# dt columns in plain fp32 among the z units, and the hi part of the first expert query's weights made in gaps of the cross attention

### What does this kernel compute?

```python
for i in range(DEPTH):                                   # DEPTH = 2
    hn = rmsnorm(x, norm_mix[i])
    proj = hn @ w_in[i]                                  # 1024 x 6672
    q, k, v, s5_u, ssd_z, ssd_xbc, ssd_dt, gates = _split_in_proj(proj)   # ssd_dt: 16 columns
    branch_a = sliding_window_attention(q, k, v, attn_sinks[i]) @ w_attn_out[i]
    ys5 = jax.nn.gelu(s5_mixer(s5_u, ...))
    branch_b = (ys5 @ s5_glu_a[i]) * jax.nn.sigmoid(ys5 @ s5_glu_b[i])
    branch_c = ssd_mixer(ssd_z, ssd_xbc, ssd_dt, ...) @ w_ssd_out[i]      # dt = softplus(ssd_dt + bias)
    x = x + merged @ w_o[i]
    x = x + memory_cross_attention(rmsnorm(x, ...), rmsnorm(mem, ...), xa_wq[i], xa_wkv[i], xa_wo[i])
    x = x + peer_ffn(rmsnorm(x, ...), peer_wq[i], ...)   # 8 heads, 16 experts of 16384 for each token and head
```

### Which lines change?

- The dt columns are multiplied from `hT32` and the fp32 weights in `par`, without the split in hi and lo: 16 plain fp32 matmuls in place of 32 of fp32r operands. They stand in TensorE's stream ahead of the second unit of the second z group, no longer behind the first transposes. Their bank is `M[0]`, not `M[5]`; the wait is for VectorE's fourth reading of the scan's inputs.
- VectorE adds the bias right behind h_lo, ahead of the convolution, and waits there for the dt product. The second addition, and the operations that made the split of the dt weights, are gone.
- The hi part of the weights of expert query 0 is made in two halves, one before and one behind the copy of the cross attention's query, and not behind its last probability copies. VectorE makes the lo part before it cuts the attention's output in two.

```diff
@@ -114,7 +114,6 @@
         w_hi, w_lo = sb("w_hi", [P, RING, UNIT], F32R), sb("w_lo", [P, RING, UNIT], F32R)
         h_hi, h_lo = sb("h_hi", [P, KT, SEQ], F32R), sb("h_lo", [P, KT, SEQ], F32R)
         b_hi, b_lo = sb("b_hi", [P, KT, SEQ], F32R), sb("b_lo", [P, KT, SEQ], F32R)
-        wdt = sb("wdt", [P, KT, 2, 16], F32R)
         arena = sb("arena", [P, SLOTS * ROW])
         gates = sb("gates", [P, 16 * SEQ])
         zs = sb("zs", [P, TT, D])
@@ -243,8 +242,8 @@
         max_ready, exp_ready, p_ready = sig("max_ready", 2), sig("exp_ready", 2), sig("p_ready", 2)
         pT_full, pT_ready = sig("pT_full", 6), sig("pT_ready", 6)
         o_full, oT_ready = sig("o_full", 2), sig("oT_ready", 2)
-        memT_in, hm_ready, wdt_ready = sig("memT_in", 16), sig("hm_ready", 1, 1), sig("wdt_ready", 1)
-        wdt_rounded = sig("wdt_rounded", 1)
+        dt_read = sig("dt_read", 1)
+        memT_in, hm_ready = sig("memT_in", 16), sig("hm_ready", 1, 1)
         memT_made, memT_out = sig("memT_made", 0), sig("memT_out", 0)
 
         s5_arg, s5_trig = sig("s5_arg", 1, 1), sig("s5_trig", 1, 1)
@@ -630,8 +629,23 @@
                 s5_outputs(2)
 
                 rows_N(lambda tt: job(J_Z + tt), U_Z, 4, 2, HALF, wT)
-                rows_N(lambda tt: job(J_Z + 2 + tt), U_Z + 4, 4, 2, HALF, wT,
-                       lambda v, tt: s5_outputs(3) if (v, tt) == (0, 0) else None)
+
+                def dt_product():
+
+                    pe.wait_ge(bu_read.sem, bu_read.at(L, 4))
+                    for tt in range(TT):
+                        for kt in range(KT):
+                            m = nc.tensor.matmul(M[0][:, tt * 16:(tt + 1) * 16], hT32[:, kt, tt * P:(tt + 1) * P],
+                                                 pr("wdt")[:, kt * 16:(kt + 1) * 16], start=(kt == 0), stop=(kt == KT - 1))
+                    m.then_inc(dt_full.sem, 1)
+
+                def among_z(v, tt):
+                    if (v, tt) == (0, 0):
+                        s5_outputs(3)
+                    if (v, tt) == (1, 0):
+                        dt_product()
+
+                rows_N(lambda tt: job(J_Z + 2 + tt), U_Z + 4, 4, 2, HALF, wT, among_z)
 
                 pe.wait_ge(p_ready.sem, p_ready.at(L, 1))
                 for G in range(KVH):
@@ -639,18 +653,6 @@
                         t = nc.tensor.transpose(M[2 + G][:, j * P:(j + 1) * P], sc0[:, 4 * G + j, :], ident)
                     t.then_inc(pT_full.sem, 1)
 
-                pe.wait_ge(ys5_pre.sem, ys5_pre.at(L, 4))
-                pe.wait_ge(wdt_ready.sem, wdt_ready.at(L, 1))
-                pe.wait_ge(h_split.sem, h_split.at(L, 1))
-                for tt in range(TT):
-                    for kt in range(KT):
-
-                        ts, out = slice(tt * P, (tt + 1) * P), M[5][:, tt * 32:(tt + 1) * 32]
-                        m = nc.tensor.matmul(out, h_hi[:, kt, ts], wdt[:, kt, :, :].rearrange("p a c -> p (a c)"),
-                                             start=(kt == 0), stop=False)
-                        m = nc.tensor.matmul(out[:, 0:16], h_lo[:, kt, ts], wdt[:, kt, 0, :], start=False,
-                                             stop=(kt == KT - 1))
-                m.then_inc(dt_full.sem, 1)
                 pe.wait_ge(pT_ready.sem, pT_ready.at(L, 2))
                 for G in range(KVH):
                     m = nc.tensor.matmul(M[4][64 * G:64 * G + 64, :], vN[:, 0, 64 * G:64 * G + 64],
@@ -658,12 +660,14 @@
                 m.then_inc(o_full.sem, 1)
 
                 pe.wait_ge(p_ready.sem, p_ready.at(L, 2))
+                pe.wait_ge(dt_read.sem, dt_read.at(L, 1))
                 for kb in range(TT):
                     for G in range(KVH):
                         for j in range(REP):
                             t = nc.tensor.transpose(M[2 * kb + G][:, j * P:(j + 1) * P],
                                                     sc1[:, 4 * G + j, kb * P:(kb + 1) * P], ident)
                         t.then_inc(pT_full.sem, 1)
+                pe.wait_ge(h_split.sem, h_split.at(L, 1))
                 for n in range(2):
                     columns_T(J_GAB + n, U_GAB + 2 * n, hT)
                 pe.wait_ge(pT_ready.sem, pT_ready.at(L, 6))
@@ -906,7 +910,6 @@
 
                 turns(0)
                 trig(0, lambda: evac(J_U, uT[:, 0:2, :]))
-                A(wdt[:, :, 0, :], pr("wdt").rearrange("p (k c) -> p k c", k=KT), ACT.Copy).then_inc(wdt_rounded.sem, 1)
                 turns(1)
                 evac(J_U + 1, uT[:, 2:4, :])
                 evac(J_Q, qT[:, 0:2, :], scale=HD ** -0.5)
@@ -1014,7 +1017,11 @@
                 weights_hi(U_XQ + 3)
                 norm_root(ms_ready.at(L, 3), 1)
                 norm_hi(lambda k: xT_full.at(L, 8 + k), pr("g_x"))
+                act.wait_ge(wq_in.sem, wq_in.at(L, 16))
+                act.wait_ge(unit_used.sem, unit_used.at(L, U_XQ + 1))
+                A(w_hi[:, 0, :], wq[:, 0, :], ACT.Copy)
                 evac(J_XQ, qxT)
+                A(w_hi[:, 1, :], wq[:, 1, :], ACT.Copy).then_inc(wq_hi.sem, 1)
                 for tt in range(TT):
                     act.wait_ge(mxx_ready.sem, mxx_ready.at(L, tt + 1))
                     for h in range(XH):
@@ -1086,8 +1093,6 @@
                         peer_weights(h, tt, True, convert)
 
 
-                act.wait_ge(unit_used.sem, unit_used.at(L, U_XO))
-                peer_hi(0)
                 norm_root(ms_ready.at(L, 4), 1)
                 norm_hi(lambda k: xT_full.at(L, 12 + k), None)
                 query_out(0)
@@ -1462,9 +1467,6 @@
                         i.then_inc(tmp_free.sem, 1)
                     dve.drain()
                     if c == 0:
-                        dve.wait_ge(wdt_rounded.sem, wdt_rounded.at(L, 1))
-                        TTn(wdt[:, :, 1, :], pr("wdt").rearrange("p (k c) -> p k c", k=KT),
-                            wdt[:, :, 0, :].bitcast(F32), ALU.subtract).then_inc(wdt_ready.sem, 1)
                         fractions(1)
                     for v in (rot_r, rot_i):
                         for b in range(4):
@@ -1489,6 +1491,9 @@
 
                 dve.wait_ge(h_rounded.sem, h_rounded.at(L, 1))
                 TTn(h_lo[:, :, :], hT32, h_hi[:, :, :].bitcast(F32), ALU.subtract).then_inc(h_split.sem, 1)
+                dve.wait_ge(dt_full.sem, dt_full.at(L, 1))
+                TTn(dts, M[0][:, 0:32].rearrange("p (t h) -> p t h", t=TT), bc(pr("dtb"), 1, [P, TT, 16]),
+                    ALU.add).then_inc(dt_read.sem, 1)
                 V.memset(xbcT[:, :, 0:3], 0.0)
                 cw = pr("convw").rearrange("p (c k) -> p c k", k=4)
                 for j in (J_X + 3, J_X + 4):
@@ -1518,12 +1523,6 @@
                 dve.wait_ge(ys5_gelu.sem, ys5_gelu.at(L, 1))
                 TTn(b_lo[:, 4:8, :], uT[:, :, :], b_hi[:, 4:8, :].bitcast(F32), ALU.subtract).then_inc(ys5_ready.sem, 1)
 
-                dve.wait_ge(dt_full.sem, dt_full.at(L, 1))
-                dt4 = M[5][:, 0:64].rearrange("p (t a h) -> p t a h", t=TT, a=2)
-                TTn(dts, dt4[:, :, 0, :], bc(pr("dtb"), 1, [P, TT, 16]), ALU.add)
-                dve.drain()
-                TTn(dts, dts, dt4[:, :, 1, :], ALU.add)
-                dve.drain()
                 TS(sp_d, dts, -1.0, None, ALU.mult)
                 dve.drain()
                 TTn(sp_a, sp_d, dts, ALU.max).then_inc(dt_arg.sem, 1)
@@ -1663,12 +1662,12 @@
                     dve.drain()
                     TTn(scx[:, tt, :, :], scx[:, tt, :, :], bc(sumx[:, tt, :], 2, [P, XH, SEQ]), ALU.mult).then_inc(
                         px_ready.sem, 1)
+                query_rest(L, 0)
                 for tt in range(TT):
                     dve.wait_ge(ox_full.sem, ox_full.at(L, tt + 1))
                     ts = slice(tt * P, (tt + 1) * P)
                     cut_in_two(b_hi[:, 0:2, ts], b_lo[:, 0:2, ts],
                                M[2 + tt][:, 0:2 * P].rearrange("p (j t) -> p j t", j=2)).then_inc(ox_ready.sem, 1)
-                query_rest(L, 0)
                 add_all(J_XO)
 
                 dve.wait_ge(gnat_in.sem, gnat_in.at(L, 16))
```

### What does the profiler show before the change?

One profiled execution on the slowest core, in us unless ns is written; L12 is line 12 of the kernel. 1 busy time (PEld: TensorE's weight loads), 2 busy tenths in 40 slices (PEclk: granted clock), 3 DMA queues, 4 the chain that ended last, 5 costly groups with the idle time before them and its releaser, 6 DMA issues.

```text
span 2172.8 us, 26301 instructions
## 1 busy us (share of the span) xinstructions
PE 1806.6 (83%) x7490; PEld 1095.8 (50%) x7490; DVE 1527.7 (70%) x3151; ACT 984.3 (45%) x2371; POOL 902.1 (42%) x646
## 2 busy tenths in 40 slices
PE   5999997488788788787889999874888888788886
PEld 5868996344244244332458699863343343343332
DVE  5895385676877876867758934846777777778765
ACT  5447443344444444444444464442444444444443
POOL 1016765134344444344410176832444444444462
PEclk9999999789999999999999999986999999999999
DMA  4334443199999999999933443514999999999997
GB/s 179 116 129 137 153 165 126 65 422 421 422 422 422 422 422 422 422 421 420 395 107 116 135 151 132 184 47 178 421 421 421 422 422 422 422 422 422 419 412 299
DMA packets 103429, 655.95 MB, mean 302 GB/s; under 512 B 11440, under 2 KB 11440, under 8 KB 35504
## 3 DMA queue, kind: packets, MB, share of 16 engines
q0 software_dynamic: 73728, 536.90, 59.5%
q1 hardware_dynamic: 29616, 117.98, 15.9%
HBM read 652.74 MB, written 2.10 MB: 301 GB/s over the span
## 4 chain that ended last, share of the span: by engine, by line
PE 19%; DVE 11%; DMA 11%; issue 3%; ACT 2%; DVEq 2%; POOL 2%; ACTq 0%; POOLq 0%
DMA arena<-in_table,idx 11%; PE psum L545 8%; PE psum L404 3%; DVE psum L1313 2%; PE psum L405 2%; PE psum L406 2%; POOL arena L352 1%; PE psum L403 1%; DVE arena L1504 1%; ACT gates L1064 1%; DVE xn L1117 1%; PE psum L416 1%; DVE arena L1471 0%; ACT small L1061 0%; PE psum L719 0%
## 5 line engine op out<-in xcount | busy, mean ns | idle before, releaser
L545 PE MATMUL psum<-arena,gates 128*128 128x512 f32 x2048 | 1004.1, 637 | 264.6 <-ACT gates L1064 263.9
L352 POOL DMA_INDIRECT arena<-in_table,idx x512 | 600.3, 1173 | 815.2 <-PE psum L545 602.9
L1313 DVE CUSTOM_DVE_ANT_0 psum<-arena,xn 128x1024 f32<-128x1024 f32 x512 | 631.7, 1234 | 290.1 <-DMA arena<-in_table,idx 258.0
L545 PEld LDWEIGHTS psum<-arena,gates 128*128 128x128 f32 x2048 | 387.3, 200 | 848.6 <-ACT gates L1064 485.4
L371 POOL TENSOR_TENSOR w_lo<-ring,w_hi 128x1024 fp32r<-128x1024 f32 x112 | 290.9, 2613 | 352.7 <-ACT w_hi L881 352.2
L1059 ACT ACTIVATE small<-small 128x1 f32<-128x1 f32 x512 | 102.7, 201 | 558.8 <-DVE small L1313 558.3
L404 PE MATMUL psum<-h_hi,w_hi 128*128 128x256 f32 x800 | 240.4, 300 | 3.0 <-DVE h_lo L1163 2.9
L405 PE MATMUL psum<-h_lo,w_hi 128*128 128x256 f32 x800 | 226.7, 283 | 0.0
L406 PE MATMUL psum<-h_hi,w_lo 128*128 128x256 f32 x800 | 226.6, 283 | 0.0
L1064 ACT ACTIVATE gates<-const,small 128x128 f32<-128x128 f32 x512 | 205.6, 402 | 36.4 <-issue 0.9
L881 ACT ACTIVATE w_hi<-ring 128x1024 fp32r<-128x1024 f32 x112 | 118.0, 1065 | 115.8 <-PE psum L406 93.1
(11 more groups left out here) (299 smaller groups left out, 2123.3 us busy)
## 6 DMA issues: line engine op xcount, KB each, us to landing
ring<-in_units SPq DMA_DIRECT2D x176, 512.0 KB, 3.5
zs<-in_wq SPq DMA_DIRECT2D x16, 1024.0 KB, 8.9
arena<-in_table,idx POOLq DMA_INDIRECT x512, 12.8
par<-in_par SPq DMA_DIRECT2D x2, 799.0 KB, 6.4
arena<-in_mem SPq DMA_DIRECT2D x1, 1024.0 KB, 6.5
x<-in_x SPq DMA_DIRECT2D x1, 1024.0 KB, 8.6
memT_scratch<-arena SPq DMA_DIRECT2D x1, 1024.0 KB, 5.0
uT<-in_g_ffn SPq DMA_DIRECT2D x2, 512.0 KB, 6.0
```

Source lines behind the costliest of these rows:

```text
L352: pool.indirect_dma_start(out=rows[:, k % SLOTS, :], out_offset=None, in_=table_d, in_offset=bass.IndirectOffsetOnAxis(ap=idx[:, tt, k:k + ...
L545: m = nc.tensor.matmul(M[2 * tt + half][:, :], diag[:, k % 4, :], rows[:, k % SLOTS, D + half * HALF:D + (half + 1) * HALF], start=(first ...
L1313: V.tensor_tensor_reduce(out=junk, in0=rows[:, s, 0:D], in1=xn[:, tt, :], scale=1.0, scalar=0.0, op0=ALU.mult, op1=ALU.add, accum_out=act_ ...
```

### How fast was the old version?

| | |
|---|---|
| time, median of 3 | 2175.98 us (2174.82 to 2177.22) |
| the profiled execution | 2174.57 us, span 2172.8 us |
| PE busy | 1806.6 us, 83% of the span |
| DVE busy | 1527.7 us, 70% |
| ACT busy | 984.3 us, 45% |
| POOL busy | 902.1 us, 42% |
| layer 0 up to the experts, 0 to 420 us | PE 360.05 us busy, DMA share 0.40, 133 GB/s |
| its experts, 420 to 1100 us | PE 556.55 us busy, DMA share 0.99, 410 GB/s |
| layer 1 up to the experts, 1100 to 1510 us | PE 346.25 us busy, DMA share 0.36, 120 GB/s |

### What was expected?

The prediction took TensorE to bound the layer where the change acts: 2 x (3.6 + 1.2 - 0.8) = +8.0 us, giving 2184.0 us, range 2179.5 to 2187.0, with slower by over 0.2% at 0.79.

### What happened to the run time?

About level: a run takes 0.37% more time than it did.

The changed kernel takes 2184.27 us (median of 6, 2180.70 to 2190.04) against 2176.60 us before (6 runs, 2174.82 to 2177.91): ratio 1.0037, 95% interval 1.0026 to 1.0048, which is 5.7 to 10.4 us slower. Where a product is said to start at some time, it is the time of its first record.

A forecast was written before the change was run, and what follows sets the result against it.

The forecast's parts named there:

- a TensorE wait grown by 3.6 us in each layer: Behind the second z group: TensorE waits some 4.9 us instead of 1.25 for ScalarE's copies, 3.6 us lost in a layer.
- 1.2 us more through VectorE: At the gates' fourth unit: its lo part comes late behind VectorE's delayed convolution, adding 1.2 us a layer, an estimate.
- 0.8 us a layer gained in the cross attention: Cross attention: VectorE adds the first output tiles at once, and TensorE's 0.8 us wait a layer goes.
- cost the same in either form: dt product: in fp32 its 16 matmuls are 32 records again, about 3.7 us, so TensorE's own work stays the same.
- VectorE's wait: Ahead of the convolution: VectorE waits about 5.2 us for the dt product and regains some 0.4 us from dropped operations.
- The wait for ScalarE's copies: Behind the second z group: TensorE waits some 4.9 us instead of 1.25 for ScalarE's copies of the transposed probabilities.
- The strongest way to no loss: Copies and convolution have slack hiding the move: 2174 us; chance of faster by over 0.2% 0.05, within 0.2% 0.16.

### Why was the prediction right in direction and size?

Forecast were 2184.0 us, from a TensorE wait grown by 3.6 us in each layer, 1.2 us more through VectorE, and 0.8 us a layer gained in the cross attention. Measured were 2184.27 us against 2176.60 us, 5.7 to 10.4 us slower. That the two numbers lie 0.3 us apart is closer than such an interval can tell and in part luck; the two terms of the loss are shown below one by one.

**The main cause.** The product for the 16 dt columns was moved ahead of work on which two other engines' chains hang, and out of time that TensorE had to spare. TensorE's busy time hardly changed (1806.6 and 1807.8 us), but the stretch from the start of the second z group to the attention's second product grew by 4.8 us in each layer. The table gives the time of each kernel and this stretch in its trace.

| kernel | time, us | the stretch, layer 0 / 1, us |
|---|---|---|
| before the change (29 runs beside the experiments) | 2176.45 | 37.05 / 37.03 |
| the changed kernel | 2184.27 | 41.82 / 41.82 |
| only the change in the cross attention (weights of expert query 0 split earlier) | 2173.84 | 37.00 / 36.96 |
| changed, VectorE reads dt behind the convolution's second tap | 2178.60 | 40.19 / 40.62 |
| changed, the same fp32 product right behind the z columns, read behind the convolution | 2175.42 | 37.40 / 37.32 |
| before the change, VectorE held up by 5.2 us ahead of the convolution | 2189.66 | 43.57 / 44.62 |

With the product back behind the z columns the loss is gone but for 0.3 us a layer in the stretch, so the place costs and not the fp32 form. With the dt part left out altogether the kernel took 2173.8 us, so the move costs 10.4 us (some 8 to 14 by the scatter of the runs; 9.6 by the stretches). Two chains of other engines' work were made later:

- VectorE waited 5.86 us (5.22 in layer 1) for the product ahead of the convolution. Behind the convolution stand the softplus and two hi parts that ScalarE makes for the gates; in layer 0 they came 4.8 us late (184.92 - 149.74 = 35.18 us behind the group's start, before 177.78 - 147.40 = 30.38), and TensorE got to its second product 4.8 us late.
- ScalarE empties the z banks and copies the transposed probabilities in a chain of 5.4 us behind the last z unit. The product used to run beside it; now TensorE waits 4.70 us for it in place of 1.25. With VectorE's reading moved out of the way this wait stays at 4.53 us, and the stretch is 3.1 and 3.6 us above before.

**The two do not add.** TensorE pays the later of the two arrivals: while it waits for ScalarE's copies, VectorE's delay runs off beside it, and only 1.14 us of it (1.20 in layer 1) is left at the gates' fourth unit. The stretches show it. ScalarE's chain alone costs 3.1 and 3.6 us, VectorE's stall put alone into the kernel before makes the fourth unit start 5.2 us later, and both together, in the changed kernel, where VectorE's chain is 4.8 us late, cost 4.8 us. (The 13.2 us that the stall alone costs are more than twice 5.2 us because the clock fell behind its wait; see the last section.) That the prediction took 3.6 + 1.2 us a layer, and not 3.6 + 4.8 us, is the reasoning that made its sum fit.

So undoing one chain gives back little. Taking VectorE's stall away shortened the stretch by 1.6 and 1.2 us, 2.8 us in all. Between the medians it is 5.7 us of the 10.4 us, but the scatter of the runs leaves 1 to 9 us, so the traces are the better guide to the shares.

**Steps that held.** The product was forecast to cost the same in either form: it takes 3.64 us as 32 fp32 records against about 3.7 us before. VectorE's wait was put at 5.2 us and was 5.86 and 5.22 us. The time from the second z group's start to the attention's first product grew by 3.55 us in layer 0, forecast 3.6; from there to the second product by another 1.2 us, forecast 1.2 as an estimate. The wait for ScalarE's copies was put at 4.9 us and was 4.70 us.

**The step that missed in size.** The gain in the cross attention was put at 0.8 us a layer, TensorE's wait for an addition of VectorE. VectorE's way from the attention's output to the next norm became shorter by 1.06 us in layer 0 and 1.22 in layer 1, and with this part alone the kernel was 2.6 us faster, 1.3 us a layer (interval 0.3 to 2.3). With the loss of 9.6 us and this gain of 2.3 us the traces give +7.3 us, where the forecast was +8.0 and the medians say +7.7.

**The other side.** The strongest way to no loss was that the chains have slack. The stall alone refutes it for VectorE, with 13.2 us, and the wait of 4.53 us that stayed in the kernel without the stall, with 3.1 us more in the stretch, refutes it for ScalarE.

**The table load in ScalarE's chain.** One table load of 1.28 us stands in it. The Trainium skill, "ScalarE: Activation LUTs", section "What ACT_TABLE_LOAD costs", states about 1283 ns for the load and about 1380 ns of drain, some 2.66 us for a switch. The trace agrees with the first number (168.53 + 1.28 us) and not with the second: the next operation starts at 169.82, 0.01 us behind the load. The Trainium skill, "Perfetto Trace Analysis", section "Optimization Strategies", says that when the matmul engine is idle, waiting for other engines, those that block the critical path are the ones to optimize. The traces agree in that sense: the busy time of TensorE was nearly the same before and after the change, and putting a read of 0.18 us on VectorE later shortened the stretch by 1.6 and 1.2 us.

**Why the profiled execution is longer still.** Part of the 5.8 us above the median lies ahead of the change. In the changed kernel TensorE did one run of products ahead of the second z group (line 617 below) at the half clock: the granted clock was 0.50 from 86 to 90 us, against 1.00 before the change. In the kernel before, a low stretch lay elsewhere (0.83 from 50 to 60 us, against 1.00 after the change). One line of PE's timeline before the change, then two after it:

```profile
85.00 3.81 PE L618 MATMUL psum<-arena 64*128 64x256 f32 x16
```
```profile
82.81 5.99 PE L617 MATMUL psum<-arena 64*128 64x256 f32 x16
88.72 1.93 PE L595 MATMUL psum<-xn,arena 128*32 128x256 f32 x16
```

The second z group starts 2.34 us later in the changed kernel (149.74 against 147.40), and 4.15 us later than in the kernel where only VectorE's reading was put later (145.59). As that kernel has all of the change that lies ahead of this place, the change does not explain it. Where the half-clock stretches fall differs from execution to execution, and probably with it the time by some microseconds: the kernel before alone spread over 8.4 us in 29 runs. What decides the place was not tried.

### What carries over to other kernels?

A product that fills another engine's latency is nearly free where it stands, and costs most of its length once it is moved ahead of the work that starts that latency (here 3.1 and 3.6 us for a product of 3.64 us), though TensorE's busy time stays the same. When a result is made earlier, look at who reads it and where in that engine's fixed order: a small read ahead of a long stretch of work passes the producer's delay on to all of it; put it behind work that needs nothing from it. Two late chains that meet again at one engine cost about the later one, so undoing one of them gives back less than its own price.

### What did the hardware show that I had not expected?

- A wait can cost more than its length. With VectorE held up by 5.2 us in the kernel before, TensorE waited 4.82 us and then took 4.38 us for a gate unit, at a mean granted clock of 0.72, against 3.06 us for the same unit before: 1.3 us on top. In layer 1 the wait was 5.17 us, the unit took 5.42 us at a granted clock of 0.50, and 2.4 us came on top. A wait of 1.14 us in the changed kernel left the unit at 3.06 us. The Trainium skill, "TensorE: Matmul & The Clock Gate", Part 1, puts it thus: "the default state is throttled, and activity releases the throttle." The windows of layer 0 agree: 1.00 ahead of the wait's end and 0.72 behind it.
- The kernel before has a half-clock stretch here too. Behind its wait of 1.25 us for ScalarE's copies 16 transposes took 3.68 us (168.90) at a granted clock of 0.50 from 168 to 172 us; 16 of the same shape took 1.97 us at full clock (186.33).
- The clock also fell where TensorE was not idle. In layer 1 of the kernel in which VectorE reads dt behind the second tap, two windows about and behind the dt product (1221.98 to 1225.62): start and end, length, busy us of PE, its weight load, DVE, ACT and POOL, granted clock, DMA share, GB/s:

```profile
1222.00:1226.00 4.00, 4.00 (x34) 3.75 (x33) 3.90 (x12) 1.60 (x2) 0.00 (x0) 0.97 0.41 131
1226.00:1230.00 4.00, 4.00 (x7) 1.71 (x6) 3.91 (x9) 1.46 (x2) 2.46 (x1) 0.60 0.02 4
```

PE is busy for all of both windows, the first nearly filled by the dt product's 16-column matmuls. The sentence quoted above does not lead one to expect this, and the measurement decides: TensorE was active, and the granted clock fell to 0.60. The 24 z records behind the product took 12.24 us in place of 10.55, 1.7 us more. Most of it came back at once, as the 16 transposes behind the wait for ScalarE's copies then took 2.48 us and not 3.68; the whole stretch was 0.4 us longer than in layer 0 (40.62 and 40.19 us). In the changed kernel the z records took 10.55 us in both layers. That the narrow matmuls bring it about is only a guess.
